# Router logits taken from the turned residual itself, in a two-layer hybrid block on one Trainium2 core

## The chip, the cores and the metric

The kernel runs on one core of one Trainium2 chip. The metric is device time in microseconds, as the median of several runs; lower is better. The engines are called TensorE (PE in the rows; PEld is its weight load), VectorE (DVE), ScalarE (ACT), GpSimd (POOL) and SyncE (SP, which only issues DMAs here).

## The reference, cut to what matters

Two layers, 512 tokens of width 1024, float32. Each layer ends in a mixture of 16 experts of which each token takes two; the router's logits come from the normalised, modulated rows.

```python
mod = cond @ ada_w[layer] + ada_b[layer]
sh1, sc1, g1, sh2, sc2, g2 = [m[:, None, :] for m in jnp.split(mod, 6, axis=-1)]
...
x = x + g1 * mix                      # mix ends in the output projection o @ w_out
h = rms_norm(x, norm_ffn[layer]) * (1 + sc2) + sh2
x = x + g2 * moe(h, router_w, router_bias, ...)

def moe(h, router_w, ...):
    t = h.reshape(-1, d)
    scores = jax.nn.sigmoid((t @ router_w).astype(jnp.float32))
    ...                               # best group of four, best two experts in it, weights
    for e in range(N_EXPERTS):
        he = jax.nn.silu(t @ w_gate[e]) * (t @ w_up[e])
        y = y + combine[:, e:e + 1] * (he @ w_down[e])
```

Since `h = x * rstd * scale + shift`, with one `rstd` for each token, the logits are also `rstd * (x @ (scale * router_w)) + shift @ router_w`.

## The kernel before, in words

The kernel is written engine by engine. Each engine runs its own list of instructions in order, and semaphores tie the lists together; there is no planner. The order in each list is therefore the order of the code, and an instruction that waits holds up all that stand behind it on its engine.

Tokens lie in four tiles of 128. At the end of each layer's mixer stands the stage that the change touches, once per layer `l`:

* **Projection** (`project_out` of TensorE, L1276). For each tile `t`, two jobs of eight matmuls of 512 columns, into three PSUM banks in turn. VectorE (`project_out`, L2465) multiplies each job's result by the gate (L2478) and adds it to x (L2481).
* **Norm of the tile** (`norm_tile`, L2433, and ScalarE's `norm_tiles`, L1656). ScalarE squares and sums the row, VectorE makes the variance, ScalarE the inverse root, VectorE refines it in four small steps (the Newton step, L2039 to L2045). Then VectorE makes the normalised rows h in two passes of 1024 columns, times root and scale (L2442), plus shift (L2445). GpSimd's `put_rows` (L836) writes each tile of h to memory (`h_rows`), from where the experts gather their tokens later.
* **Turn** (`turn_tile`, L1254). TensorE transposes h of the tile in eight blocks of 128 by 128 (line L937) into two PSUM banks; ScalarE copies the first four blocks to SBUF, VectorE the other four (`put_away`, L2450). The list of TensorE puts the turn of tile t − 1 behind the jobs of tile t.
* **Logits** (`logits`, L1267). Eight matmuls of 16 columns a tile (line L1273). Those of tiles 0 to 2 stand behind the turn of tile 2, those of tile 3 behind the turn of tile 3. In the rows a float32 matmul of this kind shows as two instructions.
* **Router** (L2612). ScalarE takes the exponential of all four tiles' logits from PSUM; VectorE then makes scores, groups, the two experts, ranks and tables in about fifty small instructions (from L2643), with a few matmuls between, and GpSimd gathers each expert's rows from `h_rows`. Ahead of its first wait VectorE's router list holds half a weight conversion (`expert_low(l, 1, 0)`, L2641, shown at L2455).

Expert weights are split into a rounded part (`expert_high`, ScalarE) and the rest (`expert_low`, VectorE), in halves of 2048 columns. Some halves are split between the tiles of this stage. SP loads the weights: two chunks at the stage's start, two when the projection's weights are used up (`chunk_used`), one at the end of the logits, one when the last tile's h is made.

At the start of the kernel GpSimd issues thirteen small parameter loads, the router's weights (1024 by 16) among them, in an order that fits the way h is laid out for its turns, eight neighbouring rows to a partition. At the same time SP loads four chunks of modulation weights of 2 MB each, on which the first norm depends.

## Time and profile before

| | us |
|---|---|
| Median of 3 runs | 1469.72 (1467.18 to 1471.01) |
| Profiled execution, span from first to last instruction | 1464.9 |
| TensorE busy in the span | 1280.1 (87%) |
| VectorE busy | 1101.5 (75%) |
| ScalarE busy | 693.7 (47%) |
| GpSimd busy | 311.9 (21%) |

The page of the profiled execution gives its span and no separate time for what lies before the first and behind the last instruction; the median of the runs is 4.8 us above the span. The busy shares are means over stages with different limits: one stage can be bound by TensorE and the next by a chain of short steps. The rows below therefore come from timelines of single stretches. In a timeline each row has its start and its duration in us, the engine, the line of the code, what was written from what, and how many instructions were merged; in brackets stands the idle time before it and what ended that.

### The profile page before, as it was taken

The page shows a single profiled execution, that of the slowest core. Times are in us where ns is not written, and L with a number is a line of the kernel's source. Part 1 is how long each engine was busy: PE and PEld are TensorE (multiplying, and loading weights), DVE is VectorE, ACT ScalarE, POOL GpSimd, SP SyncE. Part 2 cuts the span into 40 slices and gives each one's busy share as a digit, 9 for nine tenths or more (in the row PEclk, how much of TensorE's full clock was granted, in tenths as well). Part 3 has the DMA queues.
Part 4 walks back from the last instruction along what each step waited for, and adds up shares of the span by engine and source line. Part 5 has one row for each costly group of instructions (what it writes and reads, how often), then busy time and mean ns, then how long its engine had stood idle before and what let it go on. Part 6 is the DMA issues. An engine that isn't in the chain of part 4 may idle for free. (4 is left out here: it accounts for less than half of the span.)

```text
span 1464.9 us, 15502 instructions
## 1 busy us (share of the span) xinstructions
PE 1280.1 (87%) x6000; PEld 970.2 (66%) x6000; DVE 1101.5 (75%) x1324; ACT 693.7 (47%) x890; POOL 311.9 (21%) x129
## 2 busy tenths in 40 slices
PE   4798997859899959999999967986898799999992
PEld 1476885659884557888888754444446588888882
DVE  2757986667783657999999946967357499999994
ACT  2222344222251316777777714227522377777770
POOL 2100000000000001555555310000000145555541
PEclk9799998979999959999999977997996799999997
DMA  9788626011703257999999546354006499999955
GB/s 328 259 266 272 214 96 211 19 44 58 259 2 130 87 219 273 375 391 382 373 378 373 225 157 240 115 203 183 1 29 258 142 358 385 377 381 392 380 206 191
DMA packets 63856, 338.17 MB, mean 231 GB/s; under 512 B 11837, under 2 KB 12350, under 8 KB 49700
## 3 DMA queue, kind: packets, MB, share of 16 engines
q1 hardware_dynamic: 51428, 311.00, 57.3%
q0 software_dynamic: 11536, 22.91, 4.5%
q10 hardware_dynamic: 816, 3.23, 0.6%
q8 instruction: 50, 0.82, 0.2%
q14 instruction: 26, 0.21, 0.0%
HBM read 325.64 MB, written 28.84 MB: 242 GB/s over the span
## 5 line engine op out<-in xcount | busy, mean ns | idle before, releaser
L1421 PE MATMUL ps<-ring_r,work_r 128*128 128x512 f32 x536 | 212.7, 397 | 0.0
L2455 DVE TENSOR_TENSOR ring_r<-ring,early_mod_r 128x2048 fp32r<-128x2048 f32 x76 | 188.7, 2512 | 21.2 <-ACT early_mod_r L1576 20.7
L1419 PE MATMUL ps<-early_mod_r,work_r 128*128 128x512 f32 x468 | 187.8, 401 | 7.7 <-DVE work_r L2758 4.7
L834 POOL TENSOR_TENSOR work<-work,early_mod 128x1024 f32<-128x1024 f32 x30 | 158.1, 5271 | 157.3 <-ACT work L1576 157.3
L1576 ACT ACTIVATE work<-ps 128x512 f32<-128x512 f32 (+3 forms) x121 | 80.5, 670 | 224.8 <-PE ps L1421 134.7
L1420 PE MATMUL ps<-early_mod_r,work_r 128*128 128x512 f32 x468 | 183.1, 391 | 0.0
L1576 ACT ACTIVATE work_r<-ring 128x2048 fp32r<-128x2048 f32 (+2 forms) x87 | 133.8, 1558 | 89.2 <-PE ps L946 89.2
L1576 ACT ACTIVATE early_mod_r<-ring 128x2048 fp32r<-128x2048 f32 x79 | 147.6, 1910 | 0.3 <-PE ps L1421 0.3
L937 PE MATMUL ps<-const,work 128*128 128x128 f32 x712 | 106.4, 293 | 44.2 <-DMA work<-h_rows,row_i 11.9
L1419 PE MATMUL ps<-work_r 128*128 128x512 f32 x324 | 132.9, 410 | 6.8 <-DVE work_r L2758 4.7
L937 PEld LDWEIGHTS ps<-const,work 128*128 128x128 f32 x712 | 90.1, 151 | 68.7 <-issue 15.0
L2455 DVE TENSOR_TENSOR ring_r<-ring,work_r 128x2048 fp32r<-128x2048 f32 x52 | 130.4, 2533 | 1.1 <-ACT work_r L1576 1.1
L1420 PE MATMUL ps<-work_r 128*128 128x512 f32 x324 | 128.9, 398 | 0.0
L1421 PEld LDWEIGHTS ps<-ring_r,work_r 128*128 128x128 f32 x536 | 102.7, 192 | 23.1
L1286 PE MATMUL ps<-ring,hT 128*128 128x512 f32 x256 | 111.1, 593 | 1.4 <-ACTq L2025 0.7
L1419 PEld LDWEIGHTS ps<-early_mod_r,work_r 128*128 128x128 f32 x468 | 88.2, 188 | 29.0 <-DVE work_r L2758 8.1
L1420 PEld LDWEIGHTS ps<-early_mod_r,work_r 128*128 128x128 f32 x468 | 88.4, 189 | 17.0
L826 POOL DMA_INDIRECT work<-h_rows,row_i x32 | 57.3, 1790 | 177.9 <-PE ps L937 130.1
L1286 PEld LDWEIGHTS ps<-ring,hT 128*128 128x128 f32 x256 | 48.2, 190 | 60.8 <-issue 58.3
L1310 PE MATMUL ps<-ring,hT 128*128 128x512 f32 x192 | 86.2, 608 | 1.9 <-ACT hT L1576 1.9
L1576 ACT ACTIVATE work_r<-ps 128x512 fp32r<-128x512 f32 (+1 forms) x66 | 53.3, 810 | 66.4 <-PE ps L937 66.4
L1419 PEld LDWEIGHTS ps<-work_r 128*128 128x128 f32 x324 | 62.7, 194 | 23.0 <-DVE work_r L2758 7.7
(330 smaller groups left out, 2448.3 us busy)
## 6 DMA issues: line engine op xcount, KB each, us to landing
ring<-in_moe_w_up_dram SPq DMA_DIRECT2D x33, 2048.0 KB, 10.8
early_mod<-in_ada_w_dram SPq DMA_DIRECT2D x80, 512.0 KB, 4.4
ring<-in_moe_w_gate_dram SPq DMA_DIRECT2D x19, 2048.0 KB, 9.6
hT<-in_moe_w_down_dram SPq DMA_DIRECT2D x16, 2048.0 KB, 9.9
ring<-in_moe_w_down_dram SPq DMA_DIRECT2D x15, 2048.0 KB, 10.2
work<-in_moe_w_gate_dram SPq DMA_DIRECT2D x14, 2048.0 KB, 10.8
ring<-in_ab_w_in_dram SPq DMA_DIRECT2D x7, 2048.0 KB, 10.4
ring<-in_ada_w_dram SPq DMA_DIRECT2D x4, 2048.0 KB, 23.6
```

Source lines behind the costliest of these rows:

```text
L826: nc.gpsimd.indirect_dma_start(xg[buf], None, h_rows[l], bass.IndirectOffsetOnAxis(rows_, 0), bounds_check=SEQ - 1, oob_is_err=False).then ...
L834: return nc.gpsimd.tensor_tensor(yb[buf], yb[buf], mod[:, 5 * D:6 * D], ALU.mult)
L937: return nc.tensor.transpose(dst, src, ident[0:k, 0:k])
L1286: ins = mm(bank((2 * t + n) % 3), oT[:, k, cols(t)], slot(c0 + n)[:, k], start=(k == 0), stop=(k == 7))
L1310: ins = mm(bank(j % 4), hT[:, k, cols(t)], slot(c)[:, k], start=(k == 0), stop=(k == 7))
L1419: mm(out, a_lo, w_hi, start=first_, stop=False)
L1420: mm(out, a_hi, w_hi, start=False, stop=False)
L1421: return mm(out, a_hi, w_lo, start=False, stop=last_)
L1576: return nc.scalar.activation(out, in_, fn, **kw)
L2455: v.tensor_tensor(half_of(l, m, half, True), half_of(l, m, half), highs[(2 * m + half) % MHIGHS].bitcast(F32), ALU.subtract).then_inc(SV.s ...
```

## The change

The turn takes x, not h, as soon as the tile's residual is added. The router's weights are multiplied by the scale (`router_weights`, new, once per layer, on VectorE before the first job's result): scale and shift, which lie along the columns in every partition, are brought into partition order by a product with the identity and a sum over each block of 128. The shift's part of the logits is a lot of eight matmuls of its own, behind the second tile's jobs, whose weights are the shift's column repeated 128 times as a view. `token_logits` (new) multiplies each tile's logits by the token's root and adds the shift's part, on VectorE. TensorE's list is reordered: logits of tile t − 2 behind the turn of tile t − 1, and the release of the projection's weights ahead of the turn of tile 2. The last tile's rows of h are made behind its turn's copy and between the token logits of tile 2 and those of tile 3. ScalarE copies the last turn before two weight conversions, where it did so behind them, and takes the exponential from SBUF. The router's weights are loaded in the order of x's columns. A rounded copy of the identity that nothing read is gone. Lists of semaphore steps and small buffers are left out here.

```diff
+        def logit_bank(t):
+            return bank(LOGIT_BANK if t + 1 < TT else 4, TT, NE)[:, t]
...
-            param(router_w, a["router_w"].rearrange("(p k) e -> p k e", p=P))
+            param(router_w, a["router_w"].rearrange("(k p) e -> p k e", p=P))
...
             def turn_tile(l, t):
 
                 u = TT * l + t
-                pe.wait_ge(TN_DVE.sem, TN_DVE.at(u, "h"))
+                pe.wait_ge(outp_dve.sem, outp_dve.at(2 * u + 1, "x"))
                 if t >= 2:
                     pe.wait_ge(TN_ACT_EV.sem, TN_ACT_EV.at(u - 2, "ev"))
                     pe.wait_ge(TN_DVE_EV.sem, TN_DVE_EV.at(u - 2, "ev"))
                 for half, name in enumerate(("lo", "hi")):
                     for k in range(4):
                         kk = 4 * half + k
-                        ins = turn(bank(4 + 2 * (t % 2) + half)[:, cols(k)], h[:, t, kk * P:kk * P + P])
+                        ins = turn(bank(4 + 2 * (t % 2) + half)[:, cols(k)], x[:, t, kk * P:kk * P + P])
                     ins.then_inc(TN_PE.sem, TN_PE.one(name))
 
             def logits(l, t):
...
                 u = TT * l + t
                 pe.wait_ge(TN_ACT_EV.sem, TN_ACT_EV.at(u, "ev"))
                 pe.wait_ge(TN_DVE_EV.sem, TN_DVE_EV.at(u, "ev"))
+                if t == 0:
+                    pe.wait_ge(amod_dve.sem, amod_dve.at(0, f"rs{l}"))
                 for k in range(KD):
-                    ins = mm(bank(LOGIT_BANK, TT, NE)[:, t], hT[:, k, cols(t)], router_w[:, k], start=(k == 0), stop=(k == 7))
-                return ins
+                    ins = mm(logit_bank(t), hT[:, k, cols(t)], router_ws[:, k], start=(k == 0), stop=(k == 7))
+                ins.then_inc(RT_PE.sem, RT_PE.one(f"logits{t}" if t + 1 < TT else "logits"))
 
             def project_out(l):
                 c0 = first[("abo", 0) if l == 0 else ("swo", 1)]
...
                         for k in range(KD):
                             ins = mm(bank((2 * t + n) % 3), oT[:, k, cols(t)], slot(c0 + n)[:, k], start=(k == 0), stop=(k == 7))
                         ins.then_inc(outp_pe.sem, outp_pe.one("job"))
+                    if t == 1:
+                        pe.wait_ge(amod_dve.sem, amod_dve.at(0, f"rw{l}"))
+                        for k in range(KD):
+                            ins = mm(bank(LOGIT_BANK)[:, 64:64 + NE], ffn_cols[:, 1, k:k + 1].to_broadcast([P, P]), router_w[:, k], start=(k == 0), stop=(k == 7))
+                        ins.then_inc(RT_PE.sem, RT_PE.one("shift"))
+                    if t == 3:
+                        pe.wait_ge(outp_pe.sem, outp_pe.at(j, "job"))
+                        pe.sem_inc(chunk_used, 2)
                     if t:
                         turn_tile(l, t - 1)
-                pe.wait_ge(outp_pe.sem, outp_pe.at(j, "job"))
-                pe.sem_inc(chunk_used, 2)
-                for t in range(TT - 1):
-                    logits(l, t)
+                    if t >= 2:
+                        logits(l, t - 2)
+                logits(l, TT - 2)
                 turn_tile(l, TT - 1)
-                logits(l, TT - 1).then_inc(RT_PE.sem, RT_PE.one("logits"))
+                logits(l, TT - 1)
...
                     if 0 < t < TT - 1:
                         put_away(t - 1)
+                put_away(TT - 1)
                 for half in range(2):
                     expert_high(l, 1, half)
-                put_away(TT - 1)
...
-                act.wait_ge(RT_PE.sem, RT_PE.at(l, "logits"))
-                f(r_e, bank(LOGIT_BANK, TT, NE), ACT.Exp, scale=-1.0).then_inc(RT_ACT.sem, RT_ACT.one("exp"))
+                act.wait_ge(RT_DVE.sem, RT_DVE.at(l, "lg3"))
+                f(r_e, r_e, ACT.Exp, scale=-1.0).then_inc(RT_ACT.sem, RT_ACT.one("exp"))
...
-            def norm_tile(l, t):
+            def router_weights(l):
+
+                A = amod_dve
+                for n, (name, row) in enumerate((("scale", mod[:, 4 * D:5 * D]), ("shift", mod[:, 3 * D:4 * D]))):
+                    if n:
+                        dve.wait_ge(A.sem, A.at(0, f"scale{l}"))
+                    v.tensor_tensor(hx_tmp.rearrange("p (k q) -> p k q", k=KD), row.rearrange("p (k q) -> p k q", k=KD),
+                                    ident.unsqueeze(1).to_broadcast([P, KD, P]), ALU.mult).then_inc(A.sem, A.one(f"d{name}{l}"))
+                    dve.wait_ge(A.sem, A.at(0, f"d{name}{l}"))
+                    v.tensor_reduce(ffn_cols[:, n], hx_tmp.rearrange("p (k q) -> p k q", k=KD), AX.X, ALU.add).then_inc(A.sem, A.one(f"{name}{l}"))
+                dve.wait_ge(A.sem, A.at(0, f"shift{l}"))
+                v.tensor_tensor(router_ws, router_w, ffn_cols[:, 0].unsqueeze(2).to_broadcast([P, KD, NE]), ALU.mult).then_inc(A.sem, A.one(f"rw{l}"))
+
+            def token_logits(l, t):
+
+                dve.wait_ge(RT_PE.sem, RT_PE.at(l, f"logits{t}" if t + 1 < TT else "logits"))
+                v.scalar_tensor_tensor(out=r_e[:, t], in0=logit_bank(t), scalar=rstd[:, t:t + 1], in1=shifted_logits,
+                                       op0=ALU.mult, op1=ALU.add).then_inc(RT_DVE.sem, RT_DVE.one(f"lg{t}"))
+
+            def norm_root(l, t):
                 u = TT * l + t
-                shift, scale = mod[:, 3 * D:4 * D], mod[:, 4 * D:5 * D]
                 c = slice(t, t + 1)
                 dve.wait_ge(TN_ACT.sem, TN_ACT.at(u, "ss"))
                 v.tensor_scalar(var[:, c], ss[:, c], 1.0 / D, EPS, ALU.mult, ALU.add).then_inc(TN_DVE.sem, TN_DVE.one("var"))
                 dve.wait_ge(TN_DVE.sem, TN_DVE.at(u, "var"))
                 dve.wait_ge(TN_ACT.sem, TN_ACT.at(u, "root"))
                 newton(TN_DVE, u, rstd[:, c], var[:, c], nt1[:, c])
+
+            def norm_rows(l, t):
+                u = TT * l + t
+                shift, scale = mod[:, 3 * D:4 * D], mod[:, 4 * D:5 * D]
+                c = slice(t, t + 1)
                 v.scalar_tensor_tensor(out=hx_tmp, in0=x[:, t], scalar=rstd[:, c], in1=scale,
                                        op0=ALU.mult, op1=ALU.mult).then_inc(TN_DVE.sem, TN_DVE.one("hx"))
                 dve.wait_ge(TN_DVE.sem, TN_DVE.at(u, "hx"))
...
                 s_ = mod[:, 4 * D:5 * D]
                 v.scalar_tensor_tensor(out=s_, in0=s_, scalar=1.0, in1=gain2, op0=ALU.add, op1=ALU.mult).then_inc(amod_dve.sem, amod_dve.one(f"a2{l}"))
                 dve.wait_ge(amod_dve.sem, amod_dve.at(0, f"a2{l}"))
+                router_weights(l)
                 for t in range(TT):
                     for n in range(2):
                         g = mod[:, 2 * D + 512 * n:2 * D + 512 * n + 512]
...
                         dve.wait_ge(outp_dve.sem, outp_dve.at(j, "x"))
                     if t == TT - 1:
                         put_away(l, t - 1)
-                    norm_tile(l, t)
+                    norm_root(l, t)
+                    if t == 1:
+                        dve.wait_ge(RT_PE.sem, RT_PE.at(l, "shift"))
+                        v.tensor_copy(shifted_logits, bank(LOGIT_BANK)[:, 64:64 + NE]).then_inc(amod_dve.sem, amod_dve.one(f"rs{l}"))
+                    if t < TT - 1:
+                        norm_rows(l, t)
                     if 0 < t < TT - 1:
                         put_away(l, t - 1)
                         expert_low(l, 0, t - 1)
                 put_away(l, TT - 1)
+                dve.wait_ge(amod_dve.sem, amod_dve.at(0, f"rs{l}"))
+                for t in range(TT - 1):
+                    token_logits(l, t)
+                norm_rows(l, TT - 1)
+                token_logits(l, TT - 1)
...
-            v.tensor_copy(ident_r, ident)
```

## Rows read from the trace of the kernel before

**Rows 1.** The page's first line.

```profile
span 1464.9 us, 15502 instructions
```

**Rows 2.** Busy time by stretch: us, five engines, granted clock, DMA share, GB/s.

```profile
448.80:505.90 57.10, 57.10 (x147) 26.34 (x148) 28.02 (x41) 8.83 (x14) 1.61 (x3) 1.00 0.26 102
```

**Rows 3.** Timeline of PE: start, us, line, operation, [idle before, releaser].

```profile
448.79 27.73 PE L1286 MATMUL ps<-ring,hT 128*128 128x512 f32 x64 [0.72 <-ACTq L2004]
476.36 1.04 PE L937 MATMUL ps<-const,work 128*128 128x128 f32 x8
...
506.45 5.62 PE L1273 MATMUL ps<-par,hT 128*128 128x16 f32 x48
513.21 1.97 PE L937 MATMUL ps<-const,work 128*128 128x128 f32 x8 [1.14 <-DVE work L2445]
516.05 3.56 PE L1273 MATMUL ps<-par,hT 128*128 128x16 f32 x16 [0.88 <-DVE hT L2450]
...
541.58 1.97 PE L937 MATMUL ps<-const,work 128*128 128x128 f32 x8 [5.79 <-DMA work<-h_rows,row_i]
545.92 0.80 PE L1419 MATMUL ps<-work_r 128*128 128x512 f32 x1 [2.37 <-DVE work_r L2758]
```

**Rows 4.** Timeline of DVE, layer 0, from the last projection job on.

```profile
505.85 0.69 DVE L2478 TENSOR_TENSOR early_mod<-ps,early_mod 128x512 f32<-128x512 f32 x1 [3.36 <-PE ps L1286]
...
509.89 1.28 DVE L2442 SCALAR_TENSOR_TENSOR work<-x,par,early_mod 128x1024 f32<-128x1024 f32 x1
511.21 1.95 DVE L2445 TENSOR_TENSOR work<-work,early_mod 128x1024 f32<-128x1024 f32 x1
515.22 0.69 DVE L2450 COPY hT<-ps 128x512 f32<-128x512 f32 x1 [2.06 <-PE ps L937]
516.14 2.29 DVE L2455 TENSOR_TENSOR ring_r<-ring,early_mod_r 128x2048 fp32r<-128x2048 f32 x1 [0.23 <-issue]
519.91 0.20 DVE L2643 TENSOR_SCALAR work<-work 128x64 f32<-128x64 f32 x1 [1.48 <-ACT work L1576]
```

**Rows 5.** Timeline of DVE, layer 1, the same two instructions.

```profile
1107.38 0.69 DVE L2478 TENSOR_TENSOR early_mod<-ps,early_mod 128x512 f32<-128x512 f32 x1 [3.35 <-PE ps L1286]
...
1121.44 0.20 DVE L2643 TENSOR_SCALAR work<-work 128x64 f32<-128x64 f32 x1 [1.48 <-ACT work L1576]
```

**Rows 6.** Timeline of ACT, layer 0, behind the last job.

```profile
508.35 0.58 ACT L1576 ACTIVATE hT<-ps 128x512 f32<-128x512 f32 x1
...
508.92 3.70 ACT L1576 ACTIVATE early_mod_r<-ring 128x2048 fp32r<-128x2048 f32 x2
...
519.65 0.23 ACT L1576 ACTIVATE work<-ps 128x64 f32<-128x64 f32 x1 [3.02 <-PE ps L1273]
```

**Rows 7.** Busy time of PE alone in half microseconds: busy, granted clock, DMA.

```profile
511.50:512.00 0.50, 0.50 (x4) 0.54 1.16 492
...
1112.00:1112.50 0.50, 0.50 (x6) 0.79 0.99 426
```

**Rows 8.** Timeline of DVE: ahead of the first job, and a read of PSUM.

```profile
456.03 0.69 DVE L2478 TENSOR_TENSOR early_mod<-ps,early_mod 128x512 f32<-128x512 f32 x1 [6.04 <-PE ps L1286]
...
535.83 0.23 DVE L2723 TENSOR_SCALAR work<-ps 128x64 f32<-128x64 f32 x1 [0.86 <-PE ps L1414]
```

**Rows 9.** DVE groups by line and form: count, busy us, mean ns.

```profile
L2548 DVE TENSOR_REDUCE work<-work 128x20 f32<-128x1280 f32 x4 | 5.9, 1486 | 10.1 <-ACT work L1576 10.1
```

**Rows 10.** Timeline of DVE near the start of the kernel.

```profile
33.52 0.49 DVE L2088 TENSOR_SCALAR work<-ring,par 128x512 f32<-128x512 f32 x1 [6.47 <-DMA ring<-in_ada_w_dram]
```

**Rows 11.** Busy time by stretch, as Rows 2, where small loads are in flight.

```profile
24.00:28.50 4.50, 4.50 (x11) 1.61 (x9) 2.94 (x5) 0.00 (x0) 1.32 (x2) 1.00 0.94 115
38.00:40.00 2.00, 2.00 (x6) 0.48 (x4) 1.93 (x3) 0.00 (x0) 0.00 (x0) 1.00 1.05 387
42.00:46.00 4.00, 3.53 (x8) 1.05 (x6) 3.93 (x5) 0.00 (x0) 0.00 (x0) 1.00 0.93 198
```

**Rows 12.** Timeline of PE: an early expert matmul.

```profile
549.08 0.40 PE L1420 MATMUL ps<-work_r 128*128 128x512 f32 x1
```

More of the change, by code:

```diff
@@ L34 @@
 NWORK = 18540
-NPAR = 1112
+NPAR = 1152
 F32 = mybir.dt.float32
@@ L192, in build_block @@
         router_b = carve("par", NE)
+        router_ws = carve("par", KD, NE)
+        ffn_cols = carve("par", 2, KD)
+        shifted_logits = carve("par", NE)
         a_log = carve("par", HEADS)
         dt_bias = carve("par", HEADS)
-        ident_r = carve("par", P, rounded=True)
         gain_col, shift_col, scale_col = (carve("par", KD) for _ in range(3))
@@ L242, in build_block @@
         cond_act = Steps(sem("cond_act"), ["exp"])
-        amod_dve = Steps(sem("amod_dve"), ["a1", "a20", "a21"])
+        amod_dve = Steps(sem("amod_dve"), ["a1", *(f"{n}{l}" for l in range(2) for n in ("a2", "dscale", "scale", "dshift", "shift", "rw", "rs"))])
         norm_pool = Steps(sem("norm_pool"), ["h1", "h3"])
@@ L310, in build_block @@
         v_moved = sem("v_moved")
-        RT_DVE = Steps(sem("router_dve"), ["e1", "sc", "sel", "psum", "pmax", "best", "other", "gs", "gmax", "geq", "gw",
+        RT_DVE = Steps(sem("router_dve"), ["lg0", "lg1", "lg2", "lg3", "e1", "sc", "sel", "psum", "pmax", "best", "other", "gs", "gmax", "geq", "gw",
                                            "gmw", "gdiff", "selm", "max1", "eq1", "w1", "mw1", "mk1", "selm2",
@@ L316, in build_block @@
                                            "fl", "key", "top8", "nov", "ent", "enti", "ei", "ovl"])
-        RT_PE = Steps(sem("router_pe"), ["logits", "pos", "tot", "tab"])
+        RT_PE = Steps(sem("router_pe"), ["shift", "logits0", "logits1", "logits2", "logits", "pos", "tot", "tab"])
         RT_ACT = Steps(sem("router_act"), ["exp"])
```

## The prediction

> **What bounds the kernel now.** I read first the page's head, then busy time by stretch, then the timelines of TensorE, VectorE and ScalarE from the output projection to the first expert matmul, in both layers, and last the start of the kernel. The profiled execution spans 1464.9 us [rows 1]; the page gives no time of its own for what lies around the span, so I take the distance to the median of the runs, 1469.72 − 1464.9 = 4.8 us, as that, and add the sum to 1469.72. In the projection TensorE is busy 57.10 of 57.10 us at granted clock 1.00, VectorE 28.02 and ScalarE 8.83 of them [rows 2]. So TensorE sets when the last of the eight projection jobs is done. Call T the start of VectorE's multiply of that job: 505.85 in layer 0, 1107.38 in layer 1. Behind T nothing is saturated; a chain runs through engines that wait for each other: residual add, square, root, normalised rows on VectorE (1.28 + 1.95 us), the turn, its copy (0.69), the last tile's eight logit matmuls (3.56), the exponential, and then the router's first instruction [rows 3, 4, 6]. That instruction stands at T + 14.06 in both layers (519.91 − 505.85, 1121.44 − 1107.38) [rows 4, 5]. What follows, routing, gather and the experts, is a chain that starts there: TensorE waits for the gathered rows and then for VectorE before the first expert matmul at 545.92 [rows 3]. A shift of the router's start is therefore a shift of the end, once for each layer, and I find no later stage that would take it in.
>
> **What the change removes behind T.** The turn needs only x, no longer the normalised rows. The turn of the last tile, so far behind 1.28 + 1.95 us of VectorE, can follow the logits of the tile before it. The logits of tiles 0 to 2, 24 matmuls in 5.62 us, so far ran behind T while VectorE and ScalarE were at the norm, and TensorE still had to wait 1.14 us for the rows afterwards [rows 3]: they cost nothing where they stood.
>
> **What it adds ahead of T.** The eight shift matmuls stand behind job 4 and the logits of tile 0 behind job 6 of the eight, in a stream without a gap [rows 2]. Eight such matmuls (16 instructions) took 3.56 us at half clock [rows 3], so 1.78 us at full; the 48 in 5.62 us, most of them at clock 1.00, agree [rows 3, 7]. Two lots move T by 2 × 1.78 = 3.56 us. The turns are as many as before. The shift matmuls load weights from a view that repeats one column, which the trace does not show: between nothing extra and double (3.56 for that lot, the half-clock row); I take nothing, since the instruction has the same form as the logits'. Their wait for the scaled weights costs nothing: VectorE idles 6.04 us before the first job's multiply [rows 8], and in that gap go two 1024-wide products (1.28 each, by the row of that width), two 1024-wide sums (1486 ns for 1280 elements, so 1.19 each), one 128-wide product between 0.23 and 0.69, and five gaps of 0.04: 5.4 to 5.8 us [rows 4, 8, 9]. Without that cover the excess delays VectorE and not TensorE, which asks for these weights only after four jobs, 27.73 us after its start [rows 3]. VectorE's wait for the shift logits and their copy (0.23) lie in the third job's time, beside TensorE. SP's release of the next two expert loads moves from T to the new T, the two behind them wait for the last logits and rows as before; four loads of 2 MB at 387 GB/s are 22 us, and the first expert matmul comes 40 us after T [rows 3, 4, 11], so they stay hidden. The last tile's rows are written to memory later, but the gathered rows reach TensorE 21.7 us after the router's start (541.58 − 519.91), long after that [rows 3, 4].
>
> **The tail after the change,** from the new T. ScalarE's copy of tile 2 ends at T + 3.1, as now (508.35 + 0.58) [rows 6]. The logits of tile 2 wait for it on TensorE: T + 3.2 to 5.0. The last turn stands behind them in TensorE's order: 1.04 us at full clock, 1.97 at half [rows 3], so T + 6.0 or 7.0. VectorE's copy (0.69): T + 6.7 or 7.7. Then VectorE alone makes the chain, and this is the heart of the matter. Three token logits at up to 0.23 each, by the nearest read of PSUM [rows 8]: T + 7.4 or 8.4. The last tile's rows, 1.28 + 1.95 + a gap, 3.27 us [rows 4], stand ahead of the last token logits on the same engine: T + 10.7 or 11.7; TensorE's last logits, begun 0.14 after the copy, are done by T + 8.6 or 11.4 and do not matter. Last token logits: T + 10.9 or 11.9. The half expert conversion (2.29, after 0.23 of draining) stands ahead of the router's first instruction on VectorE. Today it hides beside TensorE's last logits, since VectorE idles 1.48 us behind it [rows 4]; now nothing covers it: T + 13.5 or 14.5. ScalarE's two conversions of 3.70 us now follow its last copy and end near T + 10.2; today its table switch is over at 516.63 (519.65 less 3.02 of idling), 2.4 us after the middle of the turn [rows 3, 6], so it is ready by about T + 12.6, and the exponential (0.23) is not last. The clock fell at T + 5.7 in layer 0 and T + 4.9 in layer 1 [rows 7], where the last turn now lies, so I take a value between, 13.9: a gain of 14.06 − 13.9 = 0.16 us, with 13.2 (token logits overlapping) and 14.5 as ends. Each layer: 3.56 − 0.16 = 3.4 us later, 2.7 to 4.0; two layers 6.8.
>
> Here the Trainium skill speaks otherwise (TensorE: Matmul & The Clock Gate, Why this matters for your kernels): the clock drops through idle gaps between bursts of matmuls. By it the tail, which has only short gaps, would keep full clock, and each layer would be 0.4 us better. The trace does not agree: the fall at T + 5.7 and T + 4.9 came while TensorE was busy in the whole of the half microsecond [rows 7].
>
> **The start of the kernel.** The router's weights come in 1024 pieces of 64 bytes instead of 128 of 512. VectorE waits 6.47 us, to 33.52, for the third chunk of modulation weights [rows 10], and the first norm hangs on that, so what delays that chunk delays all. Price: while the 2048 pieces of 64 and 32 bytes of another load passed, 42 to 46 us, the rate was 198 instead of 387 GB/s [rows 11], 4 × (1 − 198/387) = 1.95 us lost, 0.95 ns a piece; 896 pieces more are 0.85 us. Ends: nothing, if they fill gaps, and 4.5 × (1 − 115/387) = 3.2 us, what all the small parameter loads together lost between 24 and 28.5 us [rows 11]. I take 0.9, from the nearest pieces in size. The removed cast of the identity on VectorE frees no wait: nothing.
>
> The Trainium skill (DMA: Bandwidth & Descriptors, Why small descriptors are slow) charges a piece its 32-byte beats and some three cycles more. By it, an estimate from that page's figures, the 1024 pieces would cost about 0.2 us more than the 128, and the sum would be 0.7 lower; the row above, 0.95 ns a piece over sixteen engines, is about two and a half times dearer for a small piece.
>
> **Sum:** 6.8 + 0.9 = 7.7 us; 1469.72 + 7.7 = 1477.4. The terms' ends give 2 × 2.7 + 0 = 5.4 (1475.1) and 2 × (4.0 + 1.78) + 3.2 = 14.8 (1484.5).
>
> **Rivals.** (1) *The projection loses its clock.* Two stretches of narrow work, 1.78 + about 1 us each, now stand between wide jobs. If the clock falls there, wide matmuls run at half clock until it rises; at the experts' start that took 549.08 − 545.92 = 3.2 us [rows 3, 12], half of it lost: four places × 1.6 = 6.4 us more, 1483.8. For it: the fall during logits [rows 7]. Against: it took 5 us and more of narrow work. (2) *The inserted matmuls are half hidden*, their weight loads being pulled ahead under the wide job before them: 1.78 a layer instead of 3.56, start free: 2 × (1.78 − 0.16) = 3.2, 1472.9. Against: 48 of them in a row paid in full. (3) *The clock stays up*, and this one ends on the other side. With turns and logits drawn together TensorE might keep full clock from T through the last logits into the router and the experts; it decides if the granted clock is still 1.00 from T + 5 to the first expert matmul. Then each layer gains 0.86 in the tail (13.2), 0.93 in the turn of the gathered rows (1.97 to 1.04) and 1.6 in the experts' slow start [rows 3, 12]: 3.4 against the 3.56 paid, so 2 × 0.2 + 0.9 = 1.3, or 1471.0, not slower by what can be measured. The skill's rule on idle gaps would go part of that way. Against: the fall under unbroken work [rows 7] and TensorE's waits of 5.79 us for the gather [rows 3], which the change leaves.
>
> **How the numbers follow.** Forecast 0.72, rival 1 0.10, rival 2 0.12, rival 3 0.06. About 0.3% (4.4 us) is what a measurement of this kernel can tell from no change: the runs spread from 1467.18 to 1471.01. Slower than 1474.1: nearly all of the forecast (0.67), rival 1 (0.10), a little of rival 2 (0.02), together 0.79. Faster than 1465.3: half of rival 3 (0.03), should the routing matmuls gain from the clock too, and 0.01 of the forecast for noise, 0.04. Within: the rest, 0.04 of the forecast, 0.10 of rival 2, 0.03 of rival 3, 0.17. The range goes from 1472 to 1484: it takes in the forecast's ends but the last half microsecond and reaches to rivals 1 and 2; outside lie rival 3 and the upper part of rival 1.
>
> **What would show it.** T minus the first projection matmul longer by 3.5 us in each layer; the router's first instruction 13.2 to 14.5 us behind T, directly behind the half conversion and not behind ScalarE; a third modulation chunk at about 34.4 instead of 33.52; clock 1.00 through the projection. Wrong if the distance to T grows by under 2 us, if the tail is shorter than 12 us, or if the router starts later and the end does not.

## The result, and the profile after

The changed kernel takes 1486.13 us (1485.11 to 1488.41, 4 runs) beside 1468.91 us of the kernel before (1467.18 to 1471.01, 4 runs): ratio 1.0126, 95% interval [1.0107, 1.0145]. It is slower, as forecast, but by 17.2 us where 7.7 were forecast; the range ended at 1484. The ratios of this document leave out the only two executions in a slow state, 1950.07 and 2244.05 us of the twelve of *a_best*, which its median still counts.

The page of the profiled execution after (1488.41 us) begins so; TensorE is busy 15 us longer, GpSimd 31, VectorE hardly:

```profile
span 1486.3 us, 15590 instructions
...
PE 1295.2 (87%) x6032; PEld 976.9 (66%) x6032; DVE 1102.5 (74%) x1343; ACT 693.8 (47%) x890; POOL 342.8 (23%) x129
```

VectorE near the start of the kernel, the row that answers to [rows 10]: the third modulation chunk comes 1.82 us later.

```profile
35.34 0.49 DVE L2103 TENSOR_SCALAR work<-ring,par 128x512 f32<-128x512 f32 x1 [8.53 <-DMA ring<-in_ada_w_dram]
```

TensorE from the first projection job of layer 0 on, answering to [rows 3]. The shift lot (L1299) and the logits of tile 0 stand in the stream with 1.85 and 1.86 us each. From 516.7 on lies the tail, in which the logits of tile 2 (at 519.65) take 3.29 us, not 1.86:

```profile
455.93 27.73 PE L1294 MATMUL ps<-ring,hT 128*128 128x512 f32 x64 [0.72 <-ACTq L2019]
483.50 1.85 PE L1299 MATMUL ps<-par 128*128 128x16 f32 x16
...
500.72 1.86 PE L1281 MATMUL ps<-par,hT 128*128 128x16 f32 x16
...
516.71 1.06 PE L943 MATMUL ps<-const,x 128*128 128x128 f32 x8 [0.30 <-PE ps L1294]
517.61 1.86 PE L1281 MATMUL ps<-par,hT 128*128 128x16 f32 x16
519.65 3.29 PE L1281 MATMUL ps<-par,hT 128*128 128x16 f32 x16 [0.18 <-ACT hT L1591]
522.78 1.95 PE L943 MATMUL ps<-const,x 128*128 128x128 f32 x8
525.68 3.57 PE L1281 MATMUL ps<-par,hT 128*128 128x16 f32 x16 [0.94 <-DVE hT L2488]
```

The clock, TensorE's busy time by stretch (busy, granted clock, DMA share, GB/s): 1.00 through the inserted lots and up to 520.00, 0.52 right behind, while the logits of tile 2 run.

```profile
483.00:516.50 33.50, 33.41 (x114) 1.00 0.08 32
519.50:520.00 0.50, 0.35 (x3) 1.00 0.86 328
520.00:520.50 0.50, 0.50 (x5) 0.52 0.93 360
```

VectorE in layer 0, answering to [rows 4] and [rows 8]. Ahead of the first job's multiply it still idles 0.61 us, so `router_weights` fits into its gap. Behind T (516.51) stand the copy of the last turn, three token logits, the rows of tile 3, the last token logits, the half conversion and the router's first instruction, 15.44 us behind T:

```profile
463.10 0.69 DVE L2517 TENSOR_TENSOR early_mod<-ps,early_mod 128x512 f32<-128x512 f32 x1 [0.61 <-PE ps L1294]
...
516.51 0.69 DVE L2517 TENSOR_TENSOR early_mod<-ps,early_mod 128x512 f32<-128x512 f32 x1 [5.12 <-PE ps L1294]
...
524.84 0.69 DVE L2488 COPY hT<-ps 128x512 f32<-128x512 f32 x1 [4.31 <-PE ps L943]
525.45 0.51 DVE L2464 SCALAR_TENSOR_TENSOR work<-ps,par 128x16 f32<-128x16 f32 x3
525.87 1.28 DVE L2480 SCALAR_TENSOR_TENSOR work<-x,par,early_mod 128x1024 f32<-128x1024 f32 x1
527.18 1.95 DVE L2483 TENSOR_TENSOR work<-work,early_mod 128x1024 f32<-128x1024 f32 x1
529.28 0.23 DVE L2464 SCALAR_TENSOR_TENSOR work<-ps,par 128x16 f32<-128x16 f32 x1 [0.15 <-PE ps L1281]
529.75 2.29 DVE L2493 TENSOR_TENSOR ring_r<-ring,early_mod_r 128x2048 fp32r<-128x2048 f32 x1 [0.23 <-issue]
531.95 0.19 DVE L2692 TENSOR_SCALAR work<-work 128x64 f32<-128x64 f32 x1
```

The same two instructions in layer 1, answering to [rows 5], are 14.19 us apart:

```profile
1126.12 0.69 DVE L2517 TENSOR_TENSOR early_mod<-ps,early_mod 128x512 f32<-128x512 f32 x1 [5.12 <-PE ps L1294]
...
1140.31 0.19 DVE L2692 TENSOR_SCALAR work<-work 128x64 f32<-128x64 f32 x1
```

Last, TensorE in the expert stage of layer 0. Each pair of rows is the first and the last of 47 full-clock matmuls of 512 columns that follow one another without a wait. (Their mean distance from start to start is called the pace below.) In the kernel before they span 10.46 us, 227.5 ns from start to start:

```profile
576.07 0.39 PE L1420 MATMUL ps<-early_mod_r,work_r 128*128 128x512 f32 x1
...
586.53 0.39 PE L1421 MATMUL ps<-work_r 128*128 128x512 f32 x1
```

After, 10.63 us, 231.1 ns, in code that the change does not touch:

```profile
588.58 0.40 PE L1435 MATMUL ps<-early_mod_r,work_r 128*128 128x512 f32 x1
...
599.21 0.39 PE L1436 MATMUL ps<-work_r 128*128 128x512 f32 x1
```

Over all pairs of such matmuls with rounded operands the mean distance is 228.2 ns before (2,823 pairs) and 232.3 after (2,857); 4.1 ns a pair are 11.6 us of TensorE's time, a part of which falls into waits.

Following matched instructions of the two profiled executions (spans 1464.9 and 1486.3, 21.4 apart) gives this ledger:

| stretch, by its last instruction | later by | added here |
|---|---|---|
| third modulation chunk | 1.82 | 1.8, predicted 0.9 |
| first projection matmul, layer 0 (448.79, 455.93) | 7.14 | 5.3, no term for it |
| T, layer 0 | 10.66 | 3.52, predicted 3.56 |
| router's first instruction, layer 0 | 12.04 | 1.38, predicted −0.16 |
| first projection matmul, layer 1 (1050.32, 1065.54) | 15.22 | 3.2, no term |
| T, layer 1 | 18.74 | 3.52, predicted 3.56 |
| router's first instruction, layer 1 | 18.87 | 0.13, predicted −0.16 |
| end | 21.4 | 2.5, no term |

So 11.0 of 21.4 us arise where the code is the same. About 2 of the first 5.3 are the balance of a stretch at half clock, which lay at 119 to 126 us in before and at 148 to 155 after. Where it lies is not the change's doing: in b_all64 below, which is as fast as before, it lay at 144. The rest is a steady loss of pace. The ledger's 21.4 is more than the 17.2 between the medians: the profiled execution after was the slowest of its four, and that of before a fast one. (In all other runs on record an execution's time is 1.9 to 2.6 us above its span, so 1464.9 stands for some 1467 us, an estimate; the prediction's 4.8 us for what lies around the span is too much.)

### The profile page after: what moved, and what is told of

It is laid out like the page before. It is cut to its first block and busy times, and to the rows that moved or that the text cites. A ratio compares the mean times of both kernels' runs of the same rounds, so it can differ in the third digit from the quotient of the medians.

```text
span 1486.3 us, 15590 instructions
## 1 busy us (share of the span) xinstructions
PE 1295.2 (87%) x6032; PEld 976.9 (66%) x6032; DVE 1102.5 (74%) x1343; ACT 693.8 (47%) x890; POOL 342.8 (23%) x129
## 5 line engine op out<-in xcount | busy, mean ns | idle before, releaser
L2493 DVE TENSOR_TENSOR ring_r<-ring,early_mod_r 128x2048 fp32r<-128x2048 f32 x76 | 177.8, 2369 | 27.1 <-ACT early_mod_r L1591 26.7
L840 POOL TENSOR_TENSOR work<-work,early_mod 128x1024 f32<-128x1024 f32 x30 | 162.3, 5409 | 138.1 <-ACT work L1591 138.1
L1591 ACT ACTIVATE work<-ps 128x1024 f32<-128x1024 f32 (+2 forms) x119 | 80.1, 678 | 222.3 <-PE ps L1436 138.1
L943 PE MATMUL ps<-const,work 128*128 128x128 f32 (+1 forms) x648 | 98.0, 294 | 42.6 <-DMA work<-h_rows,row_i 12.0
L943 PEld LDWEIGHTS ps<-const,work 128*128 128x128 f32 (+1 forms) x648 | 82.8, 152 | 64.5 <-DMA work<-h_rows,row_i 12.5
L832 POOL DMA_INDIRECT work<-h_rows,row_i x32 | 78.0, 2436 | 162.1 <-PE ps L943 122.3
L845 POOL DMA_DIRECT2D h_rows<-work x8 | 4.3, 541 | 354.1 <-DVE work L2483 354.1
## 6 DMA issues: line engine op xcount, KB each, us to landing
ring<-in_moe_w_up_dram SPq DMA_DIRECT2D x33, 2048.0 KB, 10.1
work<-in_moe_w_gate_dram SPq DMA_DIRECT2D x14, 2048.0 KB, 10.3
```

Source lines behind the costliest of these rows:

```text
L832: nc.gpsimd.indirect_dma_start(xg[buf], None, h_rows[l], bass.IndirectOffsetOnAxis(rows_, 0), bounds_check=SEQ - 1, oob_is_err=False).then ...
L840: return nc.gpsimd.tensor_tensor(yb[buf], yb[buf], mod[:, 5 * D:6 * D], ALU.mult)
L845: nc.gpsimd.dma_start(h_rows[l][P * t:P * t + P, :], h[:, t]).then_inc(h_out, 16)
L943: return nc.tensor.transpose(dst, src, ident[0:k, 0:k])
L1591: return nc.scalar.activation(out, in_, fn, **kw)
L2493: v.tensor_tensor(half_of(l, m, half, True), half_of(l, m, half), highs[(2 * m + half) % MHIGHS].bitcast(F32), ALU.subtract).then_inc(SV.s ...
```

## The experiments

**Where does the loss of pace come from?** One edit of the change that the diff above leaves out among the small buffers is the length of the parameter area, which lies directly ahead of the area `work`:

```diff
-NPAR = 1112
+NPAR = 1152
```

It moves every buffer in `work` by 40 words, 160 bytes, against the other areas. Theory A says that this costs the pace. The next four kernels stand beside 1468.28 us of before (19 runs).

*a_aligned*, the changed kernel with `work` moved by 512 bytes in all:

```diff
-NPAR = 1152
+NPAR = 1240
```

> The changed kernel with the parameter area 88 words longer (NPAR 1240 for 1152), so that the work area behind it starts 512 bytes, and not 160, from where it started in the kernel before. Nothing else differs. Theory A (start address): in the changed kernel back-to-back 512-column matmuls of rounded operands start every 231 to 234 ns where they started every 227 in the kernel before, over some 2,800 of them about 10 us, because the work area moved by 160 bytes. Then this run shows 227 ns again and about 1476 us, the time first predicted. Theory B (something else in the new program or its order slows them): 231 to 234 ns and about 1486 us, as without the edit.

Measured: 1478.36 us, ratio 1.0060 [1.0037, 1.0083]; mean pace 227.9 ns. Theory A holds: with 88 words of padding the distance to before falls from 17.2 us to 10.1.

*b_shift160*, the kernel before with nothing but the moved area:

```diff
-NPAR = 1112
+NPAR = 1152
```

> The kernel before with NPAR 1152 for 1112, so that its work area starts 160 bytes later. No instruction is added or moved. Theory A: 231 to 234 ns from matmul to matmul and about 1469 + 10 = 1479 us. Theory B: 227 ns and 1469 us.

Measured: 1476.04 us, ratio 1.0052 [1.0034, 1.0070], pace 232.2 ns. The edit alone, without any other line of the change, makes the old kernel 7.6 us slower (0.0052 × 1468.3), less than the 10 that theory A expected. The 47 matmuls span 10.63 us as in after, and the first projection matmul of layer 0 comes 4.95 us later than in before, although the third chunk is as early (33.52); part of that is again the stretch at half clock, here at 146:

```profile
453.74 27.73 PE L1286 MATMUL ps<-ring,hT 128*128 128x512 f32 x64 [0.72 <-ACTq L2004]
...
582.46 0.40 PE L1420 MATMUL ps<-early_mod_r,work_r 128*128 128x512 f32 x1
...
593.09 0.39 PE L1421 MATMUL ps<-work_r 128*128 128x512 f32 x1
```

GpSimd's busy time goes with the area too (311.9 us before, 344.7 here, 302.5 in a_aligned). It can't be the whole cause, for after and this kernel also lose their pace between 60 and 440 us, where GpSimd is busy for 0.55 us; that it costs nothing in the expert stages is not shown.

*b_shift64*, the same with 64 bytes:

```diff
-NPAR = 1112
+NPAR = 1128
```

> The kernel before with NPAR 1128, work area 64 bytes later. Theory A in its narrow form (only a start 32 bytes off a 64-byte boundary is slow): 227 ns and 1469 us. In its wide form (anything off the 512-byte step counts): 231 ns or more and 1475 to 1479. Theory B: 1469.

Measured: 1476.03 us, ratio 1.0053 [1.0032, 1.0074], pace 232.0. A shift by 64 bytes costs as much, as theory A says in its wide form.

*a_rw512*, a_aligned with the router's weights put in column order ahead of the launch, so that 128 pieces of 512 bytes are loaded and not 1024 of 64 (the laying out is left out of the timed work):

```diff
-            param(router_w, a["router_w"].rearrange("(k p) e -> p k e", p=P))
+            param(router_w.rearrange("p k e -> p (k e)"), a["router_w"])
```

> As a_aligned, and the router's weights are laid out beforehand so that they load in 128 pieces of 512 bytes again, in the order the changed kernel needs. The third chunk of modulation weights landed at 35.34 in the changed kernel and at 33.52 before. If the 1024 small pieces did that: 33.5 again and 1.8 us less than a_aligned, about 1474. If not (a later landing for another reason): 35.3 and 1476.

Measured: 1476.38 us, ratio 1.0052 [1.0036, 1.0068]. The time alone could not tell it from a_aligned (1.0060), but the rows do. VectorE's wait for the third chunk in a_aligned:

```profile
35.58 0.49 DVE L2103 TENSOR_SCALAR work<-ring,par 128x512 f32<-128x512 f32 x1 [8.75 <-DMA ring<-in_ada_w_dram]
```

and in a_rw512:

```profile
33.59 0.49 DVE L2103 TENSOR_SCALAR work<-ring,par 128x512 f32<-128x512 f32 x1 [6.63 <-DMA ring<-in_ada_w_dram]
```

The small pieces cost 35.58 − 33.59 = 1.99 us. In b_shift160 and b_shift64, which ran beside these two, the chunk came at 33.52 and 33.69. (In a_rows, a_tail and a_best, which load as a_rw512 does but ran at another time, it came at 31.3; the price is therefore taken between kernels that ran together.)

**Is it an operand's own address, or the distance of two?** A matmul streams its moving operand past its stationary one, the weights loaded before. *b_stat64*, the kernel before with 16 words of padding in `work` ahead of the turned rows `xT` and `heT`, which are the stationary operands of the expert stage:

```diff
+        carve("work", 16)
         xT_at = top["work"]
```

> The kernel before with 16 words (64 bytes) of padding inside the work area, ahead of the turned x that the expert stage's matmuls take as stationary operand; what lies ahead of it, the moving operand of the expert weights' high halves among them, stays where it was. Theory A1, the stationary operand's start address sets the pace: most of the some 2,800 full-clock matmuls of 512 columns in the expert stages start 229 to 235 ns after one another instead of 227, and the time is 5 to 8 us above before. Theory A2, the moving operand's address does: pace 227 and the time as before.

Measured: 1472.34 us beside 1466.65, ratio 1.0047 [1.0030, 1.0064]. As A1 says, the pace is lost; the 47 matmuls span 10.73 us, 233.3 ns apiece:

```profile
572.95 0.40 PE L1421 MATMUL ps<-early_mod_r,work_r 128*128 128x512 f32 x1
...
583.68 0.39 PE L1422 MATMUL ps<-work_r 128*128 128x512 f32 x1
```

*b_mov64*, with two paddings, so that the two moving operands in `work` lie 64 bytes off and the stationary ones 512:

```diff
+        carve("work", 16)
         far_high = top["work"]
         carve("work", 2 * 2048)
+        carve("work", 112)
         xT_at = top["work"]
```

> The kernel before with padding in the work area such that only the two rounded high halves that are moving operands in it lie 64 bytes off, and the turned x behind them 512 bytes off. b_stat64 showed the stationary operand's address to set the pace. Theory A1, it alone does: pace 227 ns and time as before, within 0.3%. Theory A3, either operand does: the matmuls whose moving operand is in work start 229 ns or more after one another, and the time is some 2 to 4 us above before.

Measured: 1471.10 us beside 1468.48, ratio 1.0026 [1.0012, 1.0040]. A1 falls: matmuls whose moving operand lies in `work` lose their pace, though the stationary operand keeps its place within 512 bytes, and the others keep it. But A3, either operand's own address, does not fit b_shift64 either, where both lay 64 bytes off and one kind of pair was as fast as ever. Sorted by kind, the mean distance in ns of a matmul to the next of the same kind (388 to 430 pairs each; stationary always in `work`), with the bytes by which the change moved the two operands against each other:

```
kernel       moving in early_mod      moving in work
             moved by   ns            moved by   ns
before            0   228.9                0   228.5
a_aligned      +512   228.2                0   228.1
after          +160   233.1                0   229.6
b_shift160     +160   233.2                0   229.1
b_shift64       +64   232.9                0   228.2
b_stat64        +64   233.4              +64   233.4
b_mov64        +512   227.6             +448   233.9
b_all64           0   228.1                0   228.0
```

Every entry at 0 or 512 is 227.6 to 229.6, every other 232.9 to 233.9. So the distance between the two operands would decide (theory R). Pairs of unlike matmuls don't all sort so: from one whose moving operand lies in `work` to one with it in early_mod, some 60 pairs in each kernel, the distance is 227.1 ns in before and 229.1 in b_shift160, but 235.8 in b_shift64, although no operand of the first moved against the other. *b_all64* was made to refute it: all areas 64 bytes later, no distance changed.

```diff
-        start = (nc.sbuf_base + 63) // 64 * 64
+        start = (nc.sbuf_base + 63) // 64 * 64 + 64
```

> The kernel before with all seven areas laid 64 bytes later, so that every operand's own start is 64 bytes off while the distance between any two areas stays. In b_stat64, b_mov64 and b_shift64 the matmuls whose moving and stationary operand both lie in work took 233.4, 233.9 and 228.2 ns (228.5 in before; the distance between the two changed in the first two only). Theory R, the distance between the streamed operand and the weights being loaded counts: pace 227 to 229 ns everywhere and the time as before, within 0.3%. Theory P, each operand's own start counts: 231 to 234 ns and 6 to 8 us above before.

Measured: 1469.46 us beside 1469.41, ratio 0.9998 [0.9984, 1.0011]; 47 matmuls in 10.46 us:

```profile
577.37 0.39 PE L1420 MATMUL ps<-early_mod_r,work_r 128*128 128x512 f32 x1
...
587.83 0.39 PE L1421 MATMUL ps<-work_r 128*128 128x512 f32 x1
```

Theory R holds for matmuls followed by one of their kind; the unlike pairs above are left unexplained, so it is not the whole rule. Why a distance counts is open too; that one matmul streams its operand while the weights of the next are loaded is a guess that no run here tested.

**What the tail is bound by.** Without the moved area and the small pieces 0.5% stay. *a_rows* is a_rw512 with the last rows made ahead of the copy of the last turn, as in before:

```diff
-                    if t < TT - 1:
-                        norm_rows(l, t)
+                    norm_rows(l, t)
...
-                norm_rows(l, TT - 1)
```

> The kernel of a_rw512 with one step of the change undone: the last tile's normalised rows (3.23 us on VectorE) are made right after its root again, ahead of the copy of its last turned columns, where the changed kernel makes them behind that copy. Theory C, the last logits set the router's start: in the profile after, TensorE's last logits take 3.57 us at half clock and end 3.8 us behind the copy; rows made ahead of the copy leave it where the rows were not yet due (the copy waits 4.31 us idle for its turns in layer 0, 3.06 in layer 1, into which 3.23 fit to within 0.2), so the router starts when the last logits are done, as now to within 0.5 us per layer: 1475 to 1477 beside 1476.4 of a_rw512. Theory D, VectorE's rows are the chain of the tail (they stand between the copy and the router's first instruction): 3.2 us per layer come back, about 1470. Theory E, the rows delay the copy: 1478 or more.

Measured: 1476.69 us beside 1466.65 (25 runs, as for the next kernel, a_best and b_stat64), ratio 1.0063 [1.0041, 1.0085]; nothing gained, theory C. VectorE in layer 0, whose tail is 15.36 us long (13.50 in a_rw512, where the logits of tile 2 took 1.96 us and not 3.28 as here; 15.44 in after, where they took 3.29):

```profile
507.05 0.69 DVE L2517 TENSOR_TENSOR early_mod<-ps,early_mod 128x512 f32<-128x512 f32 x1 [5.12 <-PE ps L1294]
...
511.10 1.28 DVE L2480 SCALAR_TENSOR_TENSOR work<-x,par,early_mod 128x1024 f32<-128x1024 f32 x1
...
515.29 0.69 DVE L2488 COPY hT<-ps 128x512 f32<-128x512 f32 x1 [0.94 <-PE ps L943]
...
519.74 0.23 DVE L2464 SCALAR_TENSOR_TENSOR work<-ps,par 128x16 f32<-128x16 f32 x1 [3.32 <-PE ps L1281]
520.20 2.29 DVE L2493 TENSOR_TENSOR ring_r<-ring,early_mod_r 128x2048 fp32r<-128x2048 f32 x1 [0.23 <-issue]
522.41 0.19 DVE L2690 TENSOR_SCALAR work<-work 128x64 f32<-128x64 f32 x1
```

The rows are gone from behind the copy, and VectorE waits 3.32 us there for TensorE's last logits instead. Behind them the half conversion stands bare, 2.29 us ahead of the router.

*a_tail* takes it and its second half out of the router's list:

```diff
-                expert_low(l, 1, 0)
                 dve.wait_ge(RT_ACT.sem, RT_ACT.at(l, "exp"))
...
-                expert_low(l, 1, 1)
...
                 dve.wait_ge(R.sem, R.at(l, "ovl"))
+                expert_low(l, 1, 0)
+                expert_low(l, 1, 1)
```

> a_rows and one more edit: the two low halves of expert weights that VectorE makes between the router's steps are made behind the router's last step. If VectorE's own work in the router is on the path, some 4 us go in two layers, about 1472; if TensorE and the gathers hide it, 1476 as a_rows.

Measured: 1469.06 us, ratio 1.0013 [0.9998, 1.0029], some 7 us below a_rows where 4 were expected. The tails of the two profiles hold 5.0 us of that; the rest is not located and lies within the intervals. The second half's place gained nothing that shows: from the router's first instruction to the first expert matmul it takes 26.25 and 26.49 us in the two layers, 26.09 and 26.34 in a_rows. The router starts 12.16 us behind T (layer 1: 12.52), 0.56 behind the last token logits:

```profile
508.78 0.69 DVE L2517 TENSOR_TENSOR early_mod<-ps,early_mod 128x512 f32<-128x512 f32 x1 [5.12 <-PE ps L1294]
...
520.38 0.23 DVE L2464 SCALAR_TENSOR_TENSOR work<-ps,par 128x16 f32<-128x16 f32 x1 [3.33 <-PE ps L1281]
520.94 0.20 DVE L2689 TENSOR_SCALAR work<-work 128x64 f32<-128x64 f32 x1 [0.32 <-ACT work L1591]
```

The same edit on the kernel before, *b_tail*:

> The kernel before with the one edit that took some 7 us off the changed kernel (the two low halves of expert weights made behind the router's last step). Theory F, the half conversion stood on the path only in the changed kernel: in before VectorE makes it at 516.14 to 518.43 while ScalarE's exponential of the logits comes at 519.65, so nothing is gained, 1465 to 1469 beside before. Theory G, any kernel of this form gains: the router starts 2.3 us earlier in each layer, about 1462.

Measured: 1469.30 beside 1468.48 us, ratio 1.0013 [0.9998, 1.0029]: no gain, theory F. VectorE there waits for ScalarE's exponential whether or not it has the conversion to do; the router starts 14.62 us behind T (14.08 in layer 1):

```profile
504.79 0.69 DVE L2478 TENSOR_TENSOR early_mod<-ps,early_mod 128x512 f32<-128x512 f32 x1 [3.34 <-PE ps L1286]
...
514.71 0.69 DVE L2450 COPY hT<-ps 128x512 f32<-128x512 f32 x1 [2.60 <-PE ps L937]
519.41 0.20 DVE L2642 TENSOR_SCALAR work<-work 128x64 f32<-128x64 f32 x1 [4.01 <-ACT work L1576]
```

*a_best* is a_tail with the last turn ahead of the logits of tiles 1 and 2 on TensorE, and its copy ahead of the last rows on VectorE (whose token logits then wait for the logits of tile 2):

```diff
                     if t:
                         turn_tile(l, t - 1)
+                    if t == TT - 1:
+                        turn_tile(l, t)
                     if t >= 2:
                         logits(l, t - 2)
                 logits(l, TT - 2)
-                turn_tile(l, TT - 1)
                 logits(l, TT - 1)
```

> a_tail with the last tile's turns ahead of the logits of tiles 1 and 2 on TensorE, and VectorE's copy of these turns ahead of the last tile's rows. Theory: the tail of the projection is the chain root, turns, copy, logits of the last tile, so 1.86 to 2 us of logits taken out from between root and turns shorten it by 1 to 2 us per layer against a_tail: 1469 to 1470 if a_tail gives 1472, about as the kernel before. Rival: the turns wait for the root anyway and the logits only move behind them, ahead of the last logits: no change against a_tail.

Measured: 1468.21 us, ratio 1.0006 [0.9991, 1.0022], no different from before, and too close to a_tail to tell apart by the time. The tails are 1.8 and 2.0 us shorter than a_tail's, as its theory says. The turn runs at full clock now, and 48 logit matmuls follow it without a break:

```profile
509.71 1.09 PE L943 MATMUL ps<-const,x 128*128 128x128 f32 x8 [0.21 <-DVE x L2521]
510.64 7.35 PE L1281 MATMUL ps<-par,hT 128*128 128x16 f32 x48
```

The copy stands 4.05 us behind T, not 8.33 as after, and the router 10.35 us (10.55 in layer 1):

```profile
508.24 0.69 DVE L2518 TENSOR_TENSOR early_mod<-ps,early_mod 128x512 f32<-128x512 f32 x1 [5.12 <-PE ps L1294]
...
512.29 0.69 DVE L2489 COPY hT<-ps 128x512 f32<-128x512 f32 x1
...
518.03 0.24 DVE L2465 SCALAR_TENSOR_TENSOR work<-ps,par 128x16 f32<-128x16 f32 x1 [1.53 <-PE ps L1281]
518.59 0.20 DVE L2692 TENSOR_SCALAR work<-work 128x64 f32<-128x64 f32 x1 [0.32 <-ACT work L1592]
```

*a_late* is a_best with the logits of tile 0 put behind the last turn too:

```diff
-                    if t >= 2:
-                        logits(l, t - 2)
-                logits(l, TT - 2)
+                for t in range(TT - 1):
+                    logits(l, t)
```

> a_best with the logits of tile 0 taken out from ahead of the last tile's job and put behind its turns. T (VectorE's multiply of the last job) comes 1.78 us earlier in each layer. Theory H, the lots fill time that TensorE otherwise waits in the tail: behind the last turn it has logits 0 to 2 to do while the copies run, 5.6 us against a wait of 2.3, so the last logits start about 1.8 later behind T and the router starts as before: within 1.5 us of a_best in all. Rival: the insertion ahead of T is pure cost, 3.6 us come back, ratio about 0.998.

Measured: 1471.54 us beside 1468.48, ratio 1.0023 [1.0010, 1.0036], by the ratios 2.5 us above a_best with intervals that overlap. T comes 58.79 us behind the first projection matmul instead of 60.59, the router 12.11 us behind T instead of 10.35 (in layer 1 11.85 instead of 10.55): most of the 1.8 us only changes sides, theory H. TensorE then has 64 matmuls in one piece behind the last turn:

```profile
512.42 1.09 PE L943 MATMUL ps<-const,x 128*128 128x128 f32 x8 [0.21 <-DVE x L2520]
513.35 9.11 PE L1281 MATMUL ps<-par,hT 128*128 128x16 f32 x64
```

## Why the prediction came out as it did

**What failed: the sum.** "What follows, routing, gather and the experts, is a chain that starts there" and "Sum: 6.8 + 0.9 = 7.7 us" let every stage outside the projection, its tail and the start keep its length. The runs showed that they don't: the longer parameter area, to which the prediction gave no term, slowed some 2,850 matmuls by 4 ns each. b_shift160 prices it at 7.6 us [5.0, 10.3] of the 17.2, and a_aligned, without it, is 10.1 us slower than before where 7.7 were forecast. The mechanism forecast was right as far as it went; a term was missing. With it the account closes to within the noise: 7.7 + 7.6, 1.1 more at the start and 1.8 more in the two tails of the profile are 18.2, beside 17.2 measured.

**Insertion, 3.56 us a layer: right.** T moved by 3.52 in both layers, the lots took 1.85 and 1.86, and the view that repeats one column costs nothing extra. Rival 2 (half hidden) is out. So is rival 1: the clock stayed at 1.00 through both lots. What the prediction did not see is that the place of the logits hardly matters (a_late): they are on TensorE's path on either side of T once the turn no longer waits for VectorE.

**Tail, 13.9 us: right on the mean, too narrow at one end.** Layer 0 took 15.44. The prediction let the logits of tile 2 end at T + 5.0, at full clock; the clock fell inside them, at T + 3.5, where before it fell at T + 5.7 [rows 7]. They ended at T + 6.4, the turn ran at half clock, and the copy came at T + 8.33 (forecast: T + 6.0 or 7.0). Layer 1 kept its clock for longer and took 14.19. In a_aligned and a_rw512, whose tail is the same code, it was 13.49 and 14.36, 13.50 and 14.09; the mean of the six is 14.2, against 14.06 before. The order was as forecast: conversion directly ahead of the router, ScalarE not last. But VectorE's chain, "the heart of the matter", was not alone: with the rows taken out of it (a_rows), TensorE's last logits stood in their place, and from the copy's start to the last token logits it took 4.45 us instead of 4.44. Two chains were equally long, where the prediction said that the last logits "do not matter". The conversion behind both was the edit that paid, and only in this kernel: what it cost before was hidden, as the prediction said of it ("now nothing covers it").

**Start, 0.9 us: mis-sized.** 1.82 in the trace of after, 1.99 between a_aligned and a_rw512. The price of 0.95 ns a piece came from pieces of 64 and 32 bytes mixed with large loads; here it is 1.99/896 = 2.2 ns. The end of 3.2 held it. The Trainium skill's figures (DMA: Bandwidth & Descriptors, Why small descriptors are slow), by which the prediction's estimate was 0.2 us, are further off; the measurement decides.

**Rival 3** (the clock stays up through the tail) did not come about: 0.52 while TensorE was busy in the whole half microsecond. It fell while narrow matmuls ran, as in before; here a gap of 0.18 us lay 0.4 us ahead of the fall.

With its three incidental costs mended (address, pieces, conversion) and the turn moved up, the change comes out even with the kernel before: in a_best T stands 3.52 us farther behind the first projection matmul in each layer, and the router 3.7 and 3.5 us less far behind T. No version measured here beats the kernel before.

## What to carry to other kernels

A change to a buffer's length is a change to every address behind it: in a kernel bound by TensorE price it, or keep the distance between streamed operand and weights as it was (512 bytes more did no harm here), before looking for the loss in the code that changed. When work is moved, ask which conversion or copy used to stand in the shadow of the wait that goes away; it, not the moved work, was here the dearest item of the tail.

## What the runs showed of the hardware

* Full-clock float32 matmuls of 512 columns with rounded operands, followed by one of their kind, start 228 to 230 ns apart when the distance between moving and stationary operand is as in before or 512 bytes more, and 233 to 234 ns apart when it is changed by 64, 160 or 448 bytes; a shift of all operands by 64 bytes does not matter (b_all64). The Trainium skill (SBUF — State Buffer, Who interferes with whom) says that TensorE never waits on anyone. Whether it waits on another engine no run here tested; what they show is that the places of the two operands that it reads itself cost some 2% of its pace.
* The granted clock falls at points that differ between kernels whose code there is the same: in the tail of after and a_rw512 the logits of tile 2 took 3.29 and 1.96 us in layer 0, and the tail 15.44 and 13.50.
